# Three partition sums of the conditioning vectors, moved from the first feed-forward's down products into the second layer's norm

## The chip, the cores and the metric

The kernel runs on one core of one Trainium2 chip. The metric is the device time of one execution in microseconds. The kernel before takes 739.71 us (median of three runs, 738.93 to 741.12). A measurement of this kernel tells a difference of about 0.3% from no difference.

## What is computed

Two layers of a conditioned decoder trunk on 256 tokens of width 1024. Layer 0 has a native sparse attention mixer, layer 1 a latent attention mixer (MLA), and each is followed by a SwiGLU feed-forward of hidden width 2816. Ahead of every mixer and every feed-forward stands an RMS norm, and a conditioning vector `c` shifts, scales and gates each sub-layer:

```python
cond = jax.nn.silu(c)
for i in range(DEPTH):
    mod = cond @ ada_w[i] + ada_b[i]
    sh_m, sc_m, g_m, sh_f, sc_f, g_f = [t[:, None, :] for t in jnp.split(mod, 6, axis=-1)]
    hm = _rms(x, norm_mix[i]) * (1.0 + sc_m) + sh_m
    ...
    x = x + g_m * y.astype(x.dtype)
    hf = _rms(x, norm_ffn[i]) * (1.0 + sc_f) + sh_f
    x = x + g_f * _swiglu(hf, ffn_w_in[i], ffn_w_out[i])
```

The six vectors of each layer are numbered as segments 0 to 11 here: 0 to 5 are shift, scale and gate of layer 0's mixer and feed-forward, 6 to 11 those of layer 1. Segment 6 is the shift of layer 1's mixer, 7 its scale, 8 its gate, 9 the shift and 10 the scale of layer 1's feed-forward.

## The kernel before

Each engine has one program written out by hand, and semaphores hold them together. The names below are those of the code; line numbers are those of the kernel before.

**Weights.** All weights stream through a ring of four 1 MB slots (`raw`), loaded by SyncE's queue (`load`, line 552). ScalarE rounds each half slot to the matmul format (`high`, line 750, writes `w_hi`), VectorE forms the remainder (`low`, line 1099, writes `w_lo`), and TensorE (PE) makes three products of each pair (`three`, line 1781: lines 1783, 1784, 1785), so that the result has full precision. The ring's order is fixed; a slot's next load waits until VectorE is done with it, and ScalarE's next copy waits until PE is done with the slot four before.

**The first feed-forward.** Eleven units of up products (`FU`), each with its SiLU on ScalarE and gating on VectorE, and then the down products: `down_product` (line 2048) for 22 row blocks `k` of 128, each with 12 products of 512 columns. The last four blocks are made by output half and token tile, so that the residual can begin early.

**Conditioning.** Segments 0 and 1 are made at the start, 3 and 4 on PE during the first mixer. The other eight (`VEC_SEGS`, line 66) are made by VectorE: GpSimd loads `ada_w` in chunks of 128 rows into a ring of three (`supply`, line 672), and `ada_sum` (line 1172) adds each chunk, times its factor of `cond`, to one of four accumulators `acc` of 128 partitions x 1024. What is then left to do is a sum over the 128 partitions, which PE does. For a gate, `reduce_row` (line 1954) multiplies by a matrix of ones. For a shift or scale, `reduce_columns` (line 1945) makes eight products of 128 columns of `acc` as weights with one column of ones, into eight columns of a PSUM bank `sc[0]` or `sc[1]`; VectorE copies them to `ada_cols` (`ada_columns`, line 1198), and `modulation` (line 1212) makes the norm's scale of them with two small operations. Each fp32 product is recorded as two passes.

Before the change, segments 6 to 10 are reduced between products of the first feed-forward: `next_mods` (line 2315) has segment 6 ahead of the last up unit, `mixer_mods` (line 2322) has 7, 8, 9 and 10 behind down blocks 4, 7, 11 and 17. Each waits for its accumulator and for the copy of the one before.

**The norm of layer 1.** Behind the down products VectorE adds the gated result to the residual, ScalarE sums squares, and VectorE forms the root and writes the normalised rows to `scratch`. PE transposes them in five pieces (`x_batch`, line 1876), ScalarE applies scale and shift (`modulated`, line 800, through `scaled_high`, line 779), rounds to `st_hi`, and VectorE writes the remainder `st_lo` (`modulated`, line 1157). While PE waits for this, `norm_start` (line 1858) has it make idle products of 128 columns (`idle_into`, line 1853): 21 ahead of the first two pieces, 5 behind them. The in-projection of MLA follows, with 288 and then 384 columns, and then the key and value weights `mla_w_kv_b`.

**What else waits there.** GpSimd fills the padding rows of `q1_t` and `k1_t` with two DMAs of 64-column pieces (line 723). These tiles lie where the accumulators `acc` lay, and so lines 720 and 721 wait for the end of the down products and for the sum of segment 10. VectorE makes the position angles of MLA behind the norm (line 1619 on), and then the remainders of the in-projection's last four half slots (`low_to(KVB1)`, line 1647).

Of the kernel before, what the change touches and what calls it, by code (L numbers as in the profile page):

```python
# [21 lines left out]
ACT = mybir.ActivationFunctionType  # L22
# [3 lines left out]
P = 128  # L26
# [3 lines left out]
KD = D // P  # L30
# [24 lines left out]
NSEG = 12  # L55
RING = 4
DOWN_AHEAD = 3
IDLE_FIRST, IDLE_SECOND = (21, 21, 21), 5
IDLE_KEYS = (2, 6, 2)
IDLE_VALUES = 3  # L60
ARING = 3
# [1 line left out]
AQ = D // 4  # L63
EARLY = 2
PAD = 64
VEC_SEGS = (2, 5, 6, 7, 8, 9, 10, 11)
ADA_ORDER = (3, 4, 2, 5, 6, 7, 8, 9, 10, 11)
BLOCKS = D // AQ


# [10 lines left out]
DOWN0 = UP0 + 4 * FU  # L81
# [54 lines left out]
T_H1 = _batches(len(PIECES), "st")  # L136
# [8 lines left out]
T_HF1 = _batches(len(PIECES), "st")  # L145
# [8 lines left out]
def ada_at(seg):  # L154

    return ADA_ORDER.index(seg) + 1

# [35 lines left out]
def trunk(nc, x_in, c_in, positions, ada_w, ada_b, norm_mix, norm_ffn, ffn_w_in, ffn_w_out,  # L193
# [4 lines left out]
    with ctx:  # L198
# [34 lines left out]
        ada_cols = sb("ada_cols", [P, NSEG, KD], F32)  # L233
# [22 lines left out]
        sc = [ctx.enter_context(nc.psum_tensor(f"sc{n}", [P, 512], F32)) for n in range(2)]  # L256
# [91 lines left out]
        acc_summed = sem("acc_summed")  # L348
        ada_red = sem("ada_red")
        ada_out = sem("ada_out")  # L350
# [45 lines left out]

        block = ctx.enter_context(nc.Block())

        def at(i, first, stride):

            return first if i is None else i * stride + first
# [200 lines left out]
        def _(pool):  # L602
# [69 lines left out]
            def supply(seg, after_fourth=lambda: None):  # L672

                for kt in range(KD):
                    issue_next(place_of(seg) * KD + kt)
                    if kt == 3:
                        after_fourth()

            def prepare(seg):

                n = VEC_SEGS.index(seg)
                layer, s6 = divmod(seg, 6)
                link(nc.gpsimd.memset(acc[:, n % 4, :], 0.0))
                if n > 0:
                    pool.wait_ge(acc_bias, 16 * n)
                pool.dma_start(acc[0:1, n % 4, :],
                               ada_b[layer:layer + 1, s6 * D:(s6 + 1) * D]).then_inc(acc_bias, 16)
# [7 lines left out]
            prepare(5)  # L695
            supply(2)
            pool.wait_ge(o_steps, 8)
            prepare(6)
            prepare(7)
            supply(5)  # L700
            supply(6)

            def prepare_eighth():
                pool.wait_ge(ada_red, ada_at(2))
                prepare(8)

            def prepare_ninth():
                pool.wait_ge(ada_red, ada_at(5))
                prepare(9)

            supply(7, prepare_eighth)
            def prepare_tenth():
                pool.wait_ge(ada_red, ada_at(6))
                prepare(10)

            supply(8, prepare_ninth)
            supply(9, prepare_tenth)
            supply(10)

            pool.wait_ge(slot_used, IN1)  # L720
# [18 lines left out]
        def _(act):  # L739
# [60 lines left out]
            def modulated(norm, batch0, shift_seg):  # L800

                act.wait_ge(scales_ready, norm)
                for m, (k0, nk) in enumerate(PIECES):
                    scaled_high(batch0 + m, k0, nk, scale_cols[:, norm, k0:k0 + nk],
                                ada_cols[:, shift_seg, k0:k0 + nk])
# [105 lines left out]
            def before_norm(s, k, column_halves=False):  # L911

                if not column_halves:
                    high_to(s + 2)
                squares_of_x(k, 0)
                squares_of_x(k, 1, [0])
                high_to(s + 2)
                squares_of_x(k, 1, [1])  # L920
                high_to(s + 4)
# [67 lines left out]


            before_norm(DOWN0 + FK, 2, True)
            modulated(2, T_H1, 6)

            def latents(u, s_end, parts):
# [92 lines left out]
        def _(dve):  # L1087
# [17 lines left out]
            def low_to(n):  # L1105
                while made[0] < n:
                    low(made[0])
                    made[0] += 1
# [48 lines left out]
            def modulated(s):  # L1157

                low_to(s + 2)
                for m, (k0, nk) in enumerate(PIECES):  # L1160
                    scaled_low(k0, nk)
                    if 1 <= m < 3:
                        low_to(s + 2 + m)
# [34 lines left out]
            def ada_columns(seg):  # L1198
                dve.wait_ge(ada_red, ada_at(seg))
                if seg in VEC_SEGS:  # L1200
                    nc.vector.tensor_copy(ada_cols[:, seg, :], sc[seg % 2][:, 0:KD]).then_inc(ada_out, 1)
                else:
                    nc.vector.tensor_copy(ada_cols[:, seg, :].rearrange("p (j h) -> p j h", h=2),
                                          sc[place_of(seg) % 2][:, 256:512].rearrange(
                                              "p (h j r) -> p j h r", h=2, r=32)[:, :, :, 0]).then_inc(ada_out, 1)
# [6 lines left out]
            def modulation(norm, scale_seg):  # L1212

                dve.wait_ge(ada_out, ada_at(scale_seg))
                link(nc.vector.tensor_scalar(scale_cols[:, norm, :], ada_cols[:, scale_seg, :], 1.0, None,
                                             ALU.add))
                nc.vector.tensor_tensor(scale_cols[:, norm, :], scale_cols[:, norm, :],
                                        gain_cols[:, norm, :], ALU.mult).then_inc(scales_ready, 1)
# [359 lines left out]
            def first_sums(u):  # L1578

                if u == FU - 2:  # L1580
                    ada_row(5, 1)
                elif u == FU - 1:
                    ada_columns(6)

            feed_forward(UP0, DOWN0, U_UP0, T_HID0, lambda u: 4 if u in (4, 8) else 3, first_sums)
            for n in range(6 * KD - 3 * FU - 2):
                low_to(DOWN0 + 6 + n)
                ada_sum()
                if n == 2:
                    ada_columns(7)  # L1590
                elif n == 5:
                    ada_row(8, 0)
                elif n == 9:
                    ada_columns(9)
            low_to(DOWN0 + 21)
            ada_columns(10)
            low_to(DOWN0 + FK)
            modulation(2, 7)
            modulation(3, 10)
            update_x(U_DOWN0, 1, 0, (part_done, 2))  # L1600
            update_x(U_DOWN0 + 1, 1, 1, (slot_used, DOWN0 + FK), 3)
            low_to(DOWN0 + FK + 1)
# [1 line left out]

            normalise_x()
            modulated(IN1)

            dve.wait_ge(inv_ready, 1)
            two_pi = 2 * np.pi
# [168 lines left out]
        def _(pe):  # L1778
# [74 lines left out]
            def idle_into(bank, n):  # L1853

                for _ in range(n):
                    nc.tensor.matmul(bank[:, 0:P], ones[:], ident[:], start=True, stop=True)

            def norm_start(batch0, seg_read, n):

                pe.wait_ge(ada_out, ada_at(seg_read))  # L1860
                idle_into(sc[1], n)
                for m in range(2):
                    x_batch(batch0, m)
                idle_into(sc[1], IDLE_SECOND)

            def stationary(k):
                return [(st_hi[:, k, t * P:(t + 1) * P], st_lo[:, k, t * P:(t + 1) * P]) for t in range(T)]

# [7 lines left out]
            def x_batch(batch0, m):  # L1876

                k0, nk = (FIRST_PIECES if batch0 == T_H0 else PIECES)[m]
                if k0 in (0, KD // 2):

                    next_tokens()
                transposes(batch0 + m, [scratch[:, t * D + k * P:t * D + (k + 1) * P]
                                        for k in range(k0, k0 + nk) for t in range(T)])
# [56 lines left out]
            def wait_acc(seg):  # L1940
                pe.wait_ge(acc_summed, KD * (VEC_SEGS.index(seg) + 1))

                pe.wait_ge(ada_out, ada_at(seg) - 1)

            def reduce_columns(seg):

                wait_acc(seg)
                total = acc[:, VEC_SEGS.index(seg) % 4, :]
                for k in range(KD):
                    ins = nc.tensor.matmul(sc[seg % 2][:, k:k + 1], total[:, k * P:(k + 1) * P],  # L1950
                                           ones[:, 0:1], start=True, stop=True)
                ins.then_inc(ada_red, 1)

# [361 lines left out]
            def next_mods(u):  # L2315

                if u == FU - 2:
                    reduce_row(5)
                else:
                    reduce_columns(6)  # L2320

            def mixer_mods(k):

                if k == 4:
                    reduce_columns(7)
                elif k == 7:
                    reduce_row(8)
                elif k == 11:
                    reduce_columns(9)
                elif k == 17:  # L2330
                    reduce_columns(10)

            feed_forward(UP0, DOWN0, U_UP0, T_HID0, T_HF0, next_mods, mixer_mods)


            norm_start(T_H1, 10, IDLE_FIRST[1])
            unit(U_IN1, IN1, FOUR, KVL + ROT, stationary, st_wait(T_H1, x_batch))

            def latent_transposes(m):
# [77 lines left out]
                      lambda n, t: v_tok[:, t, n, :], prob1, prob1_t, mla_score, mla_value, heads_turned)  # L2417
            unit(U_OUT1, OUT1, FOUR, 512, stationary, st_wait(T_O1, mla_outputs))
            last_unit(U_OUT1 + 1, OUT1 + 4)
            norm_start(T_HF1, 10, IDLE_FIRST[2])  # L2420

            def last_mods(u):

# [28 lines left out]
```

## Time and profile before

| | before |
|---|---|
| median of three runs | 739.71 us |
| span of the profiled execution | 739.5 us |
| PE busy | 701.4 us (95%) |
| PE weight load busy | 576.6 us (78%) |
| VectorE busy | 530.6 us (72%) |
| ScalarE busy | 373.5 us (51%) |
| GpSimd busy | 89.6 us (12%) |
| mean granted PE clock | 0.996 |

Busy time is an average over stages with different limits. In the profile's names PE is TensorE, PEld its weight load, DVE VectorE, ACT ScalarE, POOL GpSimd and SP SyncE. The profiled execution is one run; its times are in microseconds from the span's start. Ends of PE's instructions are modelled, so the distance between starts tells more than a duration.

### The profile page before, as it was taken

The numbers are of one execution on the slowest core, as the hardware profiler recorded it, in microseconds if no ns is written. First come the engines' busy times: TensorE is split into PE (matmuls) and PEld (weight loads), VectorE is DVE, ScalarE is ACT, GpSimd is POOL, SyncE is SP. The second block draws the span as 40 slices with busy tenths as digits, with TensorE's granted clock in tenths as the row PEclk, the third lists the DMA queues.
The fourth block names the chain that finished last, engine by engine and source line by source line (L and its number), as shares of the span: only waits on it lengthen the run. The fifth ranks groups of instructions, "written<-read, shape, count | busy, mean of one in ns | idle before, by whom it ended". The sixth has DMA issues, their size and how long they took to land. (4 is left out here: it accounts for less than half of the span.)

```text
span 739.5 us, 10775 instructions
## 1 busy us (share of the span) xinstructions
PE 701.4 (95%) x3903; PEld 576.6 (78%) x3903; DVE 530.6 (72%) x998; ACT 373.5 (51%) x696; POOL 89.6 (12%) x175
## 2 busy tenths in 40 slices
PE   3799999998999999999999999889999999999997
PEld 2577778787878888878878887768888888878886
DVE  2346697999788889888786578978668754555544
ACT  2345566577437454444433379677565444444341
POOL 8020212000020111221211100600001000000000
PEclk9999999999999999999999999999999999999999
DMA  8997996032156999997788382601538766554621
GB/s 289 351 367 193 378 362 217 1 115 86 57 201 215 349 325 341 329 336 283 271 332 298 100 220 65 227 1 58 171 93 281 229 188 202 173 171 170 200 85 57
DMA packets 93742, 155.09 MB, mean 210 GB/s; under 512 B 5979, under 2 KB 68064, under 8 KB 93696
## 3 DMA queue, kind: packets, MB, share of 16 engines
q1 hardware_dynamic: 80768, 111.24, 45.6%
q0 software_dynamic: 12928, 43.24, 17.3%
q8 instruction: 28, 0.46, 0.2%
q14 instruction: 18, 0.15, 0.1%
HBM read 151.32 MB, written 1.05 MB: 206 GB/s over the span
## 5 line engine op out<-in xcount | busy, mean ns | idle before, releaser
L757 ACT ACTIVATE w_hi<-raw 128x1024 fp32r<-128x1024 f32 (+3 forms) x198 | 201.5, 1025 | 261.7 <-PE lin L1785 237.9
L1102 DVE TENSOR_TENSOR w_lo<-raw,w_hi 128x1024 fp32r<-128x1024 f32 (+3 forms) x198 | 233.3, 1186 | 117.9 <-ACT w_hi L757 117.5
L1783 PE MATMUL lin<-w_hi,st_hi 128*128 128x512 f32 (+2 forms) x568 | 226.3, 398 | 2.4 <-DVE w_lo L1102 2.0
L1785 PE MATMUL lin<-w_hi,st_lo 128*128 128x512 f32 (+2 forms) x568 | 219.2, 386 | 0.0
L1784 PE MATMUL lin<-w_lo,st_hi 128*128 128x512 f32 (+2 forms) x568 | 218.7, 385 | 0.0
L1783 PEld LDWEIGHTS lin<-w_hi,st_hi 128*128 128x128 f32 x568 | 107.3, 189 | 28.3 <-issue 6.2
L1785 PEld LDWEIGHTS lin<-w_hi,st_lo 128*128 128x128 f32 x568 | 107.3, 189 | 21.2
L1784 PEld LDWEIGHTS lin<-w_lo,st_hi 128*128 128x128 f32 x568 | 107.5, 189 | 19.4 <-issue 0.7
L613 POOL DMA_DIRECT2D ada_ring<-in_ada_w_dram x80 | 42.7, 534 | 378.6 <-DVE acc L1186 293.6
L1186 DVE SCALAR_TENSOR_TENSOR acc<-ada_ring,cond_b,acc 128x1024 f32<-128x1024 f32 x64 | 81.9, 1280 | 3.0 <-DMA ada_ring<-in_ada_w_dram 2.8
L1783 PE MATMUL lin<-w_hi,hid_hi 128*128 128x512 f32 x176 | 70.1, 398 | 0.0
L1785 PE MATMUL lin<-w_hi,hid_lo 128*128 128x512 f32 x176 | 69.0, 392 | 0.0
L1784 PE MATMUL lin<-w_lo,hid_hi 128*128 128x512 f32 x176 | 68.5, 389 | 0.0
L1785 PEld LDWEIGHTS lin<-w_hi,hid_lo 128*128 128x128 f32 x176 | 33.0, 188 | 7.7
L1784 PEld LDWEIGHTS lin<-w_lo,hid_hi 128*128 128x128 f32 x176 | 33.1, 188 | 7.3 <-issue 0.2
L1783 PEld LDWEIGHTS lin<-w_hi,hid_hi 128*128 128x128 f32 x176 | 33.1, 188 | 6.8 <-issue 0.2
L829 ACT ACTIVATE z<-z,nmax 128x128 f32<-128x128 f32 x64 | 28.4, 445 | 14.3 <-DVE nmax L1260 14.3
L794 ACT ACTIVATE tfull<-tp,ada_cols,scale_cols 128x256 f32<-128x256 f32 x32 | 16.6, 559 | 14.8 <-DVE scale_cols L1332 6.5
L1153 DVE TENSOR_TENSOR st_lo<-tfull,st_hi 128x512 fp32r<-128x512 f32 (+1 forms) x22 | 13.4, 607 | 12.8 <-ACT st_hi L797 12.6
L775 ACT ACTIVATE scratch<-x 128x512 f32<-128x512 f32 x16 | 10.0, 626 | 23.8 <-DVE x L1237 20.5
L1808 PE MATMUL tp<-ident,scratch 128*128 128x128 f32 x65 | 11.7, 307 | 9.5 <-DVE st_lo L1153 6.7
L1808 PE MATMUL tp<-ident,z 128*128 128x128 f32 x96 | 16.4, 281 | 3.4 <-ACT prob_t L837 3.4
(259 smaller groups left out, 853.0 us busy)
## 6 DMA issues: line engine op xcount, KB each, us to landing
raw<-in_ffn_w_in_dram SPq DMA_DIRECT2D x88, 512.0 KB, 5.2
ada_ring<-in_ada_w_dram POOLq DMA_DIRECT2D x80, 512.0 KB, 6.1
raw<-in_ffn_w_out_dram SPq DMA_DIRECT2D x22, 1024.0 KB, 5.3
raw<-in_nsa_w_in_dram SPq DMA_DIRECT2D x10, 1024.0 KB, 12.5
ada_first<-in_ada_w_dram SPq DMA_DIRECT2D x8, 1024.0 KB, 13.0
raw<-in_nsa_cmp_w_dram SPq DMA_DIRECT2D x4, 1024.0 KB, 8.5
raw<-in_nsa_w_out_dram SPq DMA_DIRECT2D x4, 1024.0 KB, 9.5
raw<-in_mla_w_out_dram SPq DMA_DIRECT2D x4, 1024.0 KB, 5.1
```

Source lines behind the costliest of these rows:

```text
L613: pool.dma_start(ada_ring[:, n % ARING, :], ada_source(a)).then_inc(ada_landed[n % ARING], 16)
L757: nc.scalar.activation(part_of(w_hi, s), raw_part(s), ACT.Copy).then_inc(hi_ready, 1)
L775: nc.scalar.activation(scratch[:, (2 * n + t) * 512:(2 * n + t + 1) * 512], x[:, t, 512 * n:512 * n + 512], ACT.Square, accum_out=stat[:, ...
L794: ins = nc.scalar.activation(dst, src, ACT.Identity, scale=scale[:, k:k + 1], bias=shift[:, k:k + 1])
L829: e = nc.scalar.activation(prob_b[:, n % 3, c0:c0 + w], prob_b[:, n % 3, c0:c0 + w], ACT.Exp, bias=nmax[:, n % 4, t:t + 1], scale=-1.0, ac ...
L1102: nc.vector.tensor_tensor(part_of(w_lo, s), raw_part(s), part_of(w_hi, s).bitcast(F32), ALU.subtract).then_inc(lo_ready, 1)
L1153: nc.vector.tensor_tensor(st_lo[:, k0:k0 + nk, :], tfull[:, m % 2, 0:nk * S].rearrange("p (k s) -> p k s", k=nk), st_hi[:, k0:k0 + nk, :]. ...
L1186: nc.vector.scalar_tensor_tensor(total, ada_ring[:, n % ARING, :], cond_b[:, kt, 0:1], total, ALU.mult, ALU.add).then_inc(acc_summed, 1)
L1783: nc.tensor.matmul(bank, a_h, w_h, start=first, stop=False)
L1784: nc.tensor.matmul(bank, a_h, w_l, start=False, stop=False)
L1785: return nc.tensor.matmul(bank, a_l, w_h, start=False, stop=last)
L1808: ins = nc.tensor.transpose(tp[batch % 2][0:rows, n * P:(n + 1) * P], src, ident[:])
```

## The change

The sums of segments 6, 9 and 10 leave the feed-forward. Segment 7 takes the place of 6 ahead of the last up unit, and the order in which segments are accumulated becomes 2, 5, 7, 8, 6, 9, 10, 11, with the same number of chunks at the same places. `norm_of_second_layer` takes the place of `norm_start` ahead of layer 1: sum 6, four idle products, sum 9, four idle products, two pieces of transposes, sum 10; the 21 and 5 idle products there go. The three sums have columns of their own in the two banks (`reduced_columns`) and no longer wait for the copy of the one before. ScalarE copies segment 6 ahead of its scaling. VectorE copies 9 and 10 and makes the scale of the next norm behind the last `st_lo`, ahead of the position angles. GpSimd's program keeps its form, with segments renamed; its wait for sum 10 ahead of the padding DMAs now means the sum in the norm.

```diff
-IDLE_FIRST, IDLE_SECOND = (21, 21, 21), 5
+IDLE_FIRST, IDLE_SECOND, IDLE_REDUCED = (21, 21), 5, 4
...
-VEC_SEGS = (2, 5, 6, 7, 8, 9, 10, 11)
-ADA_ORDER = (3, 4, 2, 5, 6, 7, 8, 9, 10, 11)
+VEC_SEGS = (2, 5, 7, 8, 6, 9, 10, 11)
+WAIT_SEGS = (6, 9, 10)
+ADA_ORDER = (3, 4, 2, 5, 7, 8, 6, 9, 10, 11)
...
+        def reduced_columns(seg):
+
+            if seg in WAIT_SEGS:
+                n = WAIT_SEGS.index(seg)
+                return sc[0][:, 0:KD] if n == 0 else sc[1][:, KD * n:KD * n + KD]
+            return sc[seg % 2][:, 0:KD]
...
             before_norm(DOWN0 + FK, 2, True)
+            act.wait_ge(ada_red, ada_at(6))
+            nc.scalar.activation(ada_cols[:, 6, :], reduced_columns(6), ACT.Copy).then_inc(ada_out, 1)
+            act.wait_ge(ada_out, ada_at(6))
             modulated(2, T_H1, 6)
...
                 elif u == FU - 1:
-                    ada_columns(6)
+                    ada_columns(7)
...
-                if n == 2:
-                    ada_columns(7)
-                elif n == 5:
+                if n == 5:
                     ada_row(8, 0)
-                elif n == 9:
-                    ada_columns(9)
-            low_to(DOWN0 + 21)
-            ada_columns(10)
             low_to(DOWN0 + FK)
             modulation(2, 7)
-            modulation(3, 10)
...
             modulated(IN1)
+            dve.wait_ge(ada_red, ada_at(10))
+            ada_columns(9)
+            ada_columns(10)
+            modulation(3, 10)
...
+            def norm_of_second_layer(n):
+
+                pe.wait_ge(ada_out, ada_at(8))
+                reduce_columns(6)
+                idle_into(sc[1][:, P:2 * P], n)
+                reduce_columns(9)
+                idle_into(sc[1][:, P:2 * P], n)
+                for m in range(2):
+                    x_batch(T_H1, m)
+                reduce_columns(10)
...
-                wait_acc(seg)
+                if seg in WAIT_SEGS:
+                    pe.wait_ge(acc_summed, KD * (VEC_SEGS.index(seg) + 1))
+                else:
+                    wait_acc(seg)
...
                 else:
-                    reduce_columns(6)
+                    reduce_columns(7)
...
-                if k == 4:
-                    reduce_columns(7)
-                elif k == 7:
+                if k == 7:
                     reduce_row(8)
-                elif k == 11:
-                    reduce_columns(9)
-                elif k == 17:
-                    reduce_columns(10)
...
-            norm_start(T_H1, 10, IDLE_FIRST[1])
+            norm_of_second_layer(IDLE_REDUCED)
```

## Rows read from the trace of the kernel before

**Rows 1.** Page, busy time and share; view of waits, 350 to 450 us.
```profile
PE 701.4 (95%) x3903; PEld 576.6 (78%) x3903; DVE 530.6 (72%) x998; ACT 373.5 (51%) x696; POOL 89.6 (12%) x175
...
ACT w_hi L757 <- PE lin L1785: 39.2, 20, 3.9
```

**Rows 2.** Timeline of PE around one sum (start, length, what).
```profile
383.71 0.39 PE L1785 MATMUL lin<-w_hi,hid_lo 128*128 128x512 f32 x1
...
389.89 0.39 PE L1785 MATMUL lin<-w_hi,hid_lo 128*128 128x512 f32 x1
390.12 1.84 PE L1950 MATMUL sc<-ones,acc 128*128 128x1 f32 x16
391.82 0.48 PE L1783 MATMUL lin<-w_hi,hid_hi 128*128 128x512 f32 x1
...
393.06 0.39 PE L1785 MATMUL lin<-w_hi,hid_lo 128*128 128x512 f32 x1
```

**Rows 3.** Timeline of PE, layer 1's norm and in-projection (in brackets idle before, releaser).
```profile
421.19 4.85 PE L1856 MATMUL sc<-ident,ones 128*128 128x128 f32 x42
426.71 0.66 PE L1808 MATMUL tp<-ident,scratch 128*128 128x128 f32 x4 [0.67 <-DVE scratch L1142]
427.20 1.28 PE L1856 MATMUL sc<-ident,ones 128*128 128x128 f32 x10
428.96 0.63 PE L1808 MATMUL tp<-ident,scratch 128*128 128x128 f32 x4 [0.48 <-DVE st_lo L1153]
...
437.42 0.34 PE L1783 MATMUL lin<-w_hi,st_hi 128*128 128x384 f32 x1
...
446.59 0.50 PE L1783 MATMUL lin<-w_hi,st_hi 128*128 128x512 f32 x1 [0.21 <-DVE st_lo L1153]
```

**Rows 4.** Timeline of ScalarE in the same stretch.
```profile
427.24 0.56 ACT L794 ACTIVATE tfull<-tp,ada_cols,scale_cols 128x256 f32<-128x256 f32 x1 [2.53 <-issue]
...
440.01 1.09 ACT L757 ACTIVATE w_hi<-raw 128x1024 fp32r<-128x1024 f32 x1
```

**Rows 5.** Timeline of VectorE: small operations in the down stage, then behind the norm.
```profile
410.27 0.17 DVE L1201 COPY ada_cols<-sc 128x8 f32<-128x8 f32 x1 [2.05 <-PE sc L1950]
...
411.49 0.17 DVE L1215 TENSOR_SCALAR scale_cols<-ada_cols 128x8 f32<-128x8 f32 x1
411.69 0.17 DVE L1217 TENSOR_TENSOR scale_cols<-scale_cols,vec_cols 128x8 f32<-128x8 f32 x1
...
435.18 0.16 DVE L1619 CAST stat<-pos_i 128x2 f32<-128x2 int32 x1
...
435.79 3.67 DVE L1102 TENSOR_TENSOR w_lo<-raw,w_hi 128x768 fp32r<-128x768 f32 x4
440.19 0.24 DVE L1115 TENSOR_SCALAR stat<-stat 128x2 f32<-128x2 f32 x2 [0.73 <-ACT proj L1006]
```

**Rows 6.** Timeline of GpSimd, the first padding DMA.
```profile
421.65 1.09 POOL L723 DMA_DIRECT2D q_t<-ident  x1 [19.70 <-PE lin L1785]
```

**Rows 7.** DMA view: 423 to 430, then 430 to 431, then 433 to 437 us.
```profile
q0 software_dynamic: 239, 0.91, 96.1%
...
raw<-in_mla_w_kv_b_dram SPq DMA_DIRECT2D x1, 1024.0 KB, 8.4
...
q0 software_dynamic: 29, 0.11, 81.0%
q1 hardware_dynamic: 6, 0.02, 10.9%
...
q1 hardware_dynamic: 343, 1.33, 92.6%
```

**Rows 8.** Windows: busy time of each engine, granted clock, DMA share, GB/s; then PE's timeline.
```profile
37.90:41.30 3.40, 3.40 (x11) 2.64 (x9) 0.16 (x1) 0.00 (x0) 0.00 (x0) 0.51 1.03 411
...
425.00:427.00 2.00, 1.33 (x13) 1.14 (x12) 1.86 (x8) 0.00 (x0) 0.00 (x0) 1.00 0.94 125
...
36.41 0.63 PE L1808 MATMUL tp<-ident,scratch 128*128 128x128 f32 x4 [2.35 <-DVE st_lo L1153]
```

More of the change, by code:

```diff
@@ L697, in _, with prepare_fifth, prepare_sixth, prepare_seventh @@
             pool.wait_ge(o_steps, 8)
-            prepare(6)
             prepare(7)
+            prepare(8)
             supply(5)
-            supply(6)
-            def prepare_eighth():
+            supply(7)
+            def prepare_fifth():
                 pool.wait_ge(ada_red, ada_at(2))
-                prepare(8)
-            def prepare_ninth():
+                prepare(6)
+            def prepare_sixth():
                 pool.wait_ge(ada_red, ada_at(5))
                 prepare(9)
-            supply(7, prepare_eighth)
-            def prepare_tenth():
-                pool.wait_ge(ada_red, ada_at(6))
+            def prepare_seventh():
+                pool.wait_ge(ada_red, ada_at(7))
                 prepare(10)
-            supply(8, prepare_ninth)
-            supply(9, prepare_tenth)
+            supply(8, prepare_fifth)
+            supply(6, prepare_sixth)
+            supply(9, prepare_seventh)
             supply(10)
@@ L1200, in ada_columns @@
                 if seg in VEC_SEGS:
-                    nc.vector.tensor_copy(ada_cols[:, seg, :], sc[seg % 2][:, 0:KD]).then_inc(ada_out, 1)
+                    nc.vector.tensor_copy(ada_cols[:, seg, :], reduced_columns(seg)).then_inc(ada_out, 1)
                 else:
@@ L1945, in reduce_columns @@
             def reduce_columns(seg):
-                wait_acc(seg)
+                if seg in WAIT_SEGS:
+                    pe.wait_ge(acc_summed, KD * (VEC_SEGS.index(seg) + 1))
+                else:
+                    wait_acc(seg)
                 total = acc[:, VEC_SEGS.index(seg) % 4, :]
+                columns = reduced_columns(seg)
                 for k in range(KD):
-                    ins = nc.tensor.matmul(sc[seg % 2][:, k:k + 1], total[:, k * P:(k + 1) * P],
+                    ins = nc.tensor.matmul(columns[:, k:k + 1], total[:, k * P:(k + 1) * P],
                                            ones[:, 0:1], start=True, stop=True)
@@ L2419, in _ @@
             last_unit(U_OUT1 + 1, OUT1 + 4)
-            norm_start(T_HF1, 10, IDLE_FIRST[2])
+            norm_start(T_HF1, 10, IDLE_FIRST[1])
             def last_mods(u):
```

## Prediction

> **What bounds the kernel now.** I read the page first: TensorE (PE) is busy for 95% of the span, every other engine for less [rows 1]. So I asked of each moved instruction whether PE has other work ready at that moment. In the first layer's down products it has: the timeline of PE shows one 128x512 product after another, with no idle time, and where a partition sum stands among them the next product starts later [rows 2]. The view of waits says the same from the other side: over these 100 us ScalarE's weight copies wait 39.2 us for PE, in 20 waits [rows 1], so the weights are there early and PE is late. In the second layer's norm it is the other way round. PE has nothing to do until VectorE has written the first normalised columns; its timeline there shows idle products, a gap that ends with VectorE's `scratch`, transposes, more idle products, and a gap that ends with `st_lo` [rows 3]. The stage is set by the chain residual, squares, root, normalise, transpose, scale, round, and PE only fills it. A microsecond of PE work taken out of the first stage is a microsecond won; put into the second it costs nothing until it overfills it.
>
> **What the removal gives.** Undisturbed, products follow each other every 0.229 us: from 383.71 to 389.89 there are 27 steps in 6.18 us. After 389.89 comes the sum of segment 9 (16 recorded passes, two for each of its 8 products), and the sixth 128x512 product behind it starts at 393.06; undisturbed it would be 389.89 + 6 x 0.229 = 391.26 [rows 2]. So one sum costs 1.80 us: 1.70 us until the next product starts, and 0.10 because the first products behind it are spaced wider. The other two sums that go show the same pattern of rows. The sum next to the last up unit stays: segment 7 takes the place of segment 6 there. Three sums leave: 3 x 1.80 = 5.40 us. What could eat this is a supply that becomes late when PE is faster. Weight copies wait for PE by several microseconds in the longest case (3.9, [rows 1]), and the order in which VectorE adds the `ada_w` chunks is kept, with only the names of segments exchanged; I charge nothing, and up to 1 us in the range.
>
> **What the norm pays before its first transposes.** The 42 idle passes start at 421.19; the first transpose starts at 426.71, after a gap of 0.67 us [rows 3]: there are 5.52 us to fill. Idle passes are 0.112 us apart: 42 of them take 4.85 us and ten take 1.28, so 32 take 3.57. I set the sum's passes at the same (16 of them end in 1.70 us, counted to the next product [rows 2]). The new filling is sum 6, 8 idle passes, sum 9, 8 idle passes: 48 x 0.112 = 5.4 us, where 42 took 4.7. It ends some 0.1 us before the normalised columns are there. Cost: 0, at most 0.2. What covers it is the normalisation, and it is nearly used up.
>
> **What it pays behind them.** Ten idle passes (427.20 to 428.48) are replaced by the 16 of sum 10: 427.20 + 16 x 0.112 = 428.99, where the transposes that follow now start at 428.96 after a gap of 0.48 us [rows 3]. That gap is filled to the last. I take 0.1 us, between 0 and 0.3, since ScalarE's scaling and all later pieces follow these transposes.
>
> **ScalarE** gets a wait for sum 6, a copy of 128x8 and a wait for itself, ahead of the norm's first scaling. Its first scaling starts at 427.24 after 2.53 us of idle time [rows 4]; sum 6 ends near 421.19 + 1.8 = 423. Such a copy takes 0.17 us on VectorE [rows 5]; on ScalarE it is not shown. Even twice that with its wait fits. Cost 0.
>
> **VectorE** loses two 128x8 copies and one pair of scale operations in the down stage, where it had time, and gets them behind the norm's last `st_lo`, with a wait for sum 10 that has ended 6 us before. Behind this wait stand the position angles at 435.18 and four weight remainders from 435.79 on, 3.67 us together [rows 5]. The new work is two copies of at most 0.17, 0.20 from the first scale operation to the second, and 0.17: at most 0.71 us, I take 0.6. The first remainder would then be ready at 435.79 + 0.92 + 0.6 = 437.31, and PE asks for it at 437.42 [rows 3]; the fourth still ends before VectorE's next wait at 440.19. Cost 0, at most 0.1, and the cover there is gone.
>
> **GpSimd** has an old wait for sum 10, followed by two DMAs that fill the padding rows of `q1_t` and `k1_t`. Now they are issued from 421.65 on, when the down products end [rows 6]; the wait will end behind sum 10, some 7.5 us later. This is what else moves. The padding itself is needed only for the scores. But its packets occupy the 16 DMA engines to 96% while moving 0.91 MB in 7 us [rows 7], so both together, 32 partitions of 16 KB each, need about 8 us. Now this lies in a stretch with no weight load. Then it falls on the two loads of `mla_w_kv_b`, the first of which is issued before 430. That load already waits behind the padding: 8.4 us to landing, and between 430 and 431 the padding has 81% of the engines, the load 10.9% [rows 7]. If the load, being first, is served first, nothing is late. If they alternate, it needs its own 3.1 us (1.33 MB in the 4 us after 433) and the 8 us of the padding, and lands near 442, where ScalarE asks for it at 440.01 [rows 4]. From there PE has until 446.59 for its first product with these weights [rows 3], which covers most of 2 us. I take 0.1, between 0 and 1.0.
>
> The Trainium skill has a rule that speaks against this part of the change: by "DMA: Bandwidth & Descriptors", section "Queues, rings and completion order", each DMA engine goes round-robin between the queues it has work for, a packet at a time. The rows from 430 to 431 look more like one queue being drained before the other. By the rule the sum would be that of rival C below, by the rows that of the forecast.
>
> **Sum.** -5.40 + 0.1 + 0.1 = -5.2 us. The profiled execution spans 739.5 us; the median of the three runs is 739.7, and the sum is small against both, so I take it from the median: 734.5 us. What is late next is still PE, in the same down products: 22 slots of 12 products at 0.229 us.
>
> **Rivals.**
> A: the clock falls once in the norm. The record has one stretch at the lower level (1.2 GHz), 37.9 to 41.3, granted 0.51; before it PE stood idle for 2.35 us [rows 8]. In this norm the idle gaps are at most 0.67 us and the clock is at 2.4 GHz throughout (425 to 427 granted 1.00). Against a fall: PE has no longer gaps than before, and the sums among the down products left the clock high. For it: there each sum stood alone among wide products, here three stand close together. A stretch of 3.4 us does 1.7 us of work; where PE has no slack left, one costs 1.7 and two cost 3.4: 736.2 to 737.9. Chance 0.14.
> B, on the other side: the clock falls early in the norm and stays low through it and the in-projection behind. Its place is the 16 us from the end of the down products to 437, its price half of the time at 1.2 GHz. It decides from 2 x 5.2 = 10.4 us on; a full 13 us would lose 6.5 and give 741. The only fall in the record lasted 3.4 us. Chance 0.05.
> C: padding and weight loads alternate, and the cover behind 440 and 437 is not enough: 1 us lost, 735.5. Chance 0.13.
> D: the change does not shorten the down stage as said, because with sums gone PE runs into late weights or late `ada_w` chunks: 1 to 4 us of the gain is given back, most likely two sums' worth, 738. Against it stand the waits of ScalarE for PE. Chance 0.06.
>
> **How the numbers follow.** The forecast has 0.62, with its own range of 733.8 to 735.2 (bounds above: 0 to 0.6 in the norm, 0 to 0.3 elsewhere). From 733.8 to 736.6 I also hold C and about half of A: 0.82. A measurement of this kernel tells about 0.3%, 2.2 us, from no change: faster means under 737.5. That holds the forecast, C, most of A and a little of D: 0.86; within 0.3%: 0.09; slower: 0.05, nearly all B.
>
> **What would show it.** Right: the down stage without three groups of 128x1 passes and 5.4 us shorter; from the end of the down products to the first transpose about the same 5.5 us as before, still released by `scratch`; clock at 1.00 there. The DMA view should show the padding from about 424 on (5.4 us earlier than 429), and ScalarE's first copy of `mla_w_kv_b` weights either still behind its own work (forecast) or ended by the DMA (C). Wrong: a granted clock under 1 between the end of the down products and the in-projection (A, B), transposes released late by PE's own queue, or products in the down stage that wait for `w_lo` (D).

## The result, and the profile after

The changed kernel takes 738.73 us (median of 20 runs, 733.24 to 742.52) where the kernel before takes 740.10 us beside it (20 runs, 738.41 to 743.17). The two medians are 1.4 us apart; the ratio on record, taken over all these runs, is 0.9972 with a 95% interval of 0.9960 to 0.9985, which is about 2.1 us faster (1.1 to 3.0). That is within the 0.3% that a measurement of this kernel tells from no difference; the forecast was 5.2 us. The profiled execution spans 737.6 us after 739.5 us.

Where the time went can be read stage by stage on the timeline of TensorE (PE). First the kernel before, the start of its down products (its other rows of this stage are [rows 2, 3]):

```profile
334.05 0.60 PE L2035 MATMUL tp<-ident,hid 128*128 128x128 f32 x4
```

Then the changed kernel (start, length, what; in brackets idle before and releaser):

```profile
333.42 0.60 PE L2058 MATMUL tp<-ident,hid 128*128 128x128 f32 x4
...
415.40 1.84 PE L1973 MATMUL sc<-ones,acc 128*128 128x1 f32 x16
417.10 1.14 PE L1864 MATMUL sc<-ident,ones 128*128 128x128 f32 x8
418.07 1.84 PE L1973 MATMUL sc<-ones,acc 128*128 128x1 f32 x16
419.78 1.82 PE L1864 MATMUL sc<-ident,ones 128*128 128x128 f32 x8
421.39 1.06 PE L1816 MATMUL tp<-ident,scratch 128*128 128x128 f32 x4
422.24 3.41 PE L1973 MATMUL sc<-ones,acc 128*128 128x1 f32 x16
425.52 1.09 PE L1816 MATMUL tp<-ident,scratch 128*128 128x128 f32 x4
...
435.45 0.41 PE L1791 MATMUL lin<-w_hi,st_hi 128*128 128x384 f32 x1
...
444.71 0.50 PE L1791 MATMUL lin<-w_hi,st_hi 128*128 128x512 f32 x1 [0.23 <-DVE st_lo L1164]
```

| stage of the profiled execution | before, us | after, us | difference |
|---|---|---|---|
| start of the down stage | 334.05 | 333.42 | -0.63 |
| down products, to the first pass behind them | 87.14 | 81.98 | -5.16 |
| norm, to the first transpose | 5.52 | 5.99 | +0.47 |
| first transpose to the first 128x512 product of the key/value weights | 19.88 | 23.32 | +3.44 |

The sum of the differences is -1.88 us, as the spans have it. The 0.63 us ahead of the down stage are not read as a gain: in the profiles of the changed kernel and of its variants, which have the same program up to there, this stage starts anywhere from 332.47 to 335.92 us. The down stage gave nearly what was forecast. It is the norm and the projection behind it that gave 3.9 us back, and the rows show in what way: sum 6 and the idle passes behind it take 1.84 and 1.14 us, and from about 420 on the same kinds of work take longer, 1.82 for the eight idle passes, 1.06 for four transposes (0.66 in [rows 3]), 3.41 for sum 10. The windows of the changed kernel (busy time of PE, weight load, VectorE, ScalarE, GpSimd, then granted clock, DMA share, GB/s) have the reason:

```profile
415.40:418.00 2.60, 2.60 (x25) 2.60 (x24) 2.21 (x5) 1.73 (x5) 0.00 (x0) 1.00 0.00 0
418.00:420.00 2.00, 2.00 (x21) 2.00 (x20) 1.65 (x11) 0.98 (x3) 0.00 (x0) 1.00 0.00 0
420.10:422.20 2.10, 2.10 (x12) 2.10 (x11) 2.10 (x5) 0.00 (x1) 0.00 (x0) 0.50 0.00 0
422.20:425.50 3.30, 3.30 (x18) 3.30 (x17) 1.63 (x4) 1.85 (x4) 0.00 (x0) 0.50 0.53 161
...
428.00:430.20 2.20, 2.20 (x12) 2.18 (x11) 1.36 (x2) 1.56 (x4) 0.52 (x1) 0.50 0.98 147
430.30:435.00 4.70, 4.70 (x38) 4.70 (x37) 2.98 (x10) 4.29 (x7) 0.00 (x0) 1.00 0.98 141
```

The granted clock is at the lower of its two levels (1.2 GHz; the upper is 2.4) from 420.05 to 430.29 us. In the kernel before it was 1.00 at this place [rows 8]. PE was not idle ahead of the fall: it is recorded busy for all of the 4.6 us from 415.40 to 420.00. ScalarE, which in [rows 4] stood idle for 2.53 us ahead of its first scaling, now waits there for PE's late transposes for 3.22 us and again for 2.54 us later, and VectorE waits behind ScalarE:

```profile
418.82 0.15 ACT L1001 ACTIVATE ada_cols<-sc 128x8 f32<-128x8 f32 x1
422.20 0.56 ACT L802 ACTIVATE tfull<-tp,ada_cols,scale_cols 128x256 f32<-128x256 f32 x1 [3.22 <-PE tp L1816]
...
426.65 1.02 ACT L802 ACTIVATE tfull<-tp,ada_cols,scale_cols 128x256 f32<-128x256 f32 x2 [2.54 <-PE tp L1816]
```

The rest of the page hardly moved. PE is busy for the same time with 36 instructions fewer ([rows 1]: 701.4 us, 3903), which is itself a sign that the ones left took longer, and ScalarE's weight copies still wait for PE (39.2 us before):

```profile
PE 701.7 (95%) x3867; PEld 577.5 (78%) x3867; DVE 529.7 (72%) x997; ACT 373.6 (51%) x697; POOL 89.3 (12%) x175
...
ACT w_hi L765 <- PE lin L1793: 36.1, 21, 3.9
```

The range of 733.24 to 742.52 goes with the clock: the four executions with a mean granted clock of 0.997 or more took 733.24 to 738.15 us, the sixteen at 0.994 or less 737.44 to 742.52. A fall of 10.24 us to half the clock takes 0.007 off the mean of a span of 737.6 us (an estimate from these numbers), so the four had no room for one.

### The profile page after: what moved, and what is told of

The parts are those of the page before. It is cut to its first block and busy times, and to the rows that moved or that the text cites. A ratio compares the mean times of both kernels' runs of the same rounds, so it can differ in the third digit from the quotient of the medians.

```text
span 737.6 us, 10703 instructions
## 1 busy us (share of the span) xinstructions
PE 701.7 (95%) x3867; PEld 577.5 (78%) x3867; DVE 529.7 (72%) x997; ACT 373.6 (51%) x697; POOL 89.3 (12%) x175
```

## Experiments

**Theory 1:** the clock falls because passes of one column (the sums) took the place of passes of 128 columns (the idle products). **Theory 2:** it falls there for another reason. **Theory 3:** late transposes and the padding transfers cost the time, and the clock only goes along.

**Wide sums.** The passes are kept in number and place, only their width changes. Product k writes 128 equal columns from place k on; the next one overwrites all but the first.

```diff
-                    ins = nc.tensor.matmul(columns[:, k:k + 1], total[:, k * P:(k + 1) * P],
-                                           ones[:, 0:1], start=True, stop=True)
+                    ins = nc.tensor.matmul(columns[:, first + k:first + k + n], total[:, k * P:(k + 1) * P],
+                                           ones[:, 0:n], start=True, stop=True)
```

Here n is 128 for segments 6, 9 and 10, `first` is the place of the segment's first column, and `columns` is the whole bank.

> The three sums in the norm are made with 128 columns of ones in place of one: product k writes 128 columns from place k on, the next product overwrites all but the first of them, so the same column sums are left. Same number of passes (48 before the first transposes' end is 32 of sums and 16 idle). Theory 1 (the granted clock falls because passes of one column took the place of passes of 128 columns): no record at 1.2 GHz between 415 and 431 us, first 128x512 kv product some 5 us earlier than before, 734.5 us (ratio to before 0.993). Theory 2 (the clock falls in the norm for another reason, for instance the order of the work or the time at which the norm comes): as the changed kernel, 738.7 us, ratio 0.997, clock at 0.50 from about 420 to 430 us. Theory 3 (it is the late transposes and the padding transfers that cost, the clock only goes along): clock 1.00 but still 737 to 739 us.

Measured: 735.71 us (733.78 to 737.07), ratio 0.9925 (0.9906 to 0.9945), 5.6 us faster than before. Its PE timeline and windows:

```profile
415.20 1.95 PE L1975 MATMUL sc<-ones,acc 128*128 128x128 f32 x16
416.98 1.06 PE L1864 MATMUL sc<-ident,ones 128*128 128x128 f32 x8
417.87 1.95 PE L1975 MATMUL sc<-ones,acc 128*128 128x128 f32 x16
419.66 1.06 PE L1864 MATMUL sc<-ident,ones 128*128 128x128 f32 x8
420.72 0.65 PE L1816 MATMUL tp<-ident,scratch 128*128 128x128 f32 x4
421.21 1.95 PE L1975 MATMUL sc<-ones,acc 128*128 128x128 f32 x16
423.06 0.63 PE L1816 MATMUL tp<-ident,scratch 128*128 128x128 f32 x4
...
440.77 0.50 PE L1791 MATMUL lin<-w_hi,st_hi 128*128 128x512 f32 x1 [0.21 <-DVE st_lo L1164]
```

```profile
415.20:418.00 2.80, 2.80 (x27) 2.80 (x26) 2.38 (x6) 1.93 (x5) 0.00 (x0) 1.00 0.00 0
418.00:420.70 2.70, 2.70 (x25) 2.52 (x23) 2.39 (x12) 0.77 (x3) 0.00 (x0) 1.00 0.00 0
...
424.00:430.00 6.00, 5.44 (x43) 5.23 (x42) 3.69 (x10) 5.90 (x11) 2.00 (x2) 1.00 1.02 244
```

A wide sum takes 1.78 us to the next pass (415.20 to 416.98), a narrow one 1.70: the 128 columns are nearly free here. The clock stays at 1.00, and the norm is 5.52 us again. PE's busy time in the first two windows is complete here as it was in the changed kernel; only the width differs. Theory 1 stands and theory 2 falls. Theory 3 falls too: the padding transfers run here as well, and with the clock at 1.00 the lost time is back.

**The kernel before with narrow idle products.** The reverse test moves no sum.

```diff
-                    nc.tensor.matmul(bank[:, 0:P], ones[:], ident[:], start=True, stop=True)
+                    nc.tensor.matmul(bank[:, 0:cols], ones[:], ident[:, 0:cols], start=True, stop=True)
...
-            norm_start(T_H1, 10, IDLE_FIRST[1])
+            norm_start(T_H1, 10, IDLE_FIRST[1], 1)
```

> The kernel before, with the idle products of the second layer's norm (21 ahead of the first transposes, 5 behind the second) made one column wide; no sum is moved. Theory 1: the granted clock falls in that norm as it does in the changed kernel, for some 3 to 10 us, and the time goes up by 1.5 to 5 us, to 742 to 745 us (ratio 1.002 to 1.007). Theory 2 and theory 3: no fall, 740 us, ratio 1.000.

Measured: 743.18 us (741.51 to 747.21), ratio 1.0030 (1.0013 to 1.0047), slower by about 2.2 us. PE's timeline, then a window:

```profile
421.24 5.29 PE L1856 MATMUL sc<-ident,ones 128*128 128x1 f32 x42
426.76 1.12 PE L1808 MATMUL tp<-ident,scratch 128*128 128x128 f32 x4 [0.23 <-DVE scratch L1142]
427.67 2.13 PE L1856 MATMUL sc<-ident,ones 128*128 128x1 f32 x10
```

```profile
425.30:429.00 3.70, 3.48 (x18) 3.39 (x18) 3.17 (x9) 1.43 (x3) 0.00 (x0) 0.50 0.96 128
```

The clock fell at 425.26, when most of the norm was over, and was back at 435.50 us. The norm is 5.52 us as before; from the first transpose to the first 128x512 product it is 22.49 us instead of 19.88, 2.6 us more. Nine of its eleven executions have a mean clock of 0.993 or less. So the width of the filling alone makes the clock fall, without any sum.

**Only sum 10 narrow.** The sums of 6 and 9 are wide (`n = P if seg in (6, 9) else 1`).

> As the run with wide sums, but the sum of segment 10, between the second transposes and the first products, has one column again. Theory 1 with the sums of 6 and 9 as the cause (the fall came at 420.05 us, ahead of sum 10): clock 1.00 and 734.5 us, ratio 0.993. Theory 1 with any narrow stretch of 1.8 us enough: the clock falls later, at some 422 to 425 us, and the time is between 735.5 and 738.7 us. Theory 2: as the changed kernel, 738.7 us.

Measured: 735.12 us (734.88 to 735.63), ratio 0.9919 (0.9902 to 0.9937). One narrow sum behind the transposes did no harm: 5.53 us to the first transpose and 20.09 from there to the first 128x512 product, all at 1.00. It is the best of all versions here, level with the wide sums, whose interval overlaps.

**Sums cut to one product.** Each moved sum keeps its first product and leaves out seven of its eight columns, so its result is not the reference's; idle products fill the place. What is left is the gain of the down stage.

```diff
-                for k in range(KD):
+                for k in range(1 if seg in WAIT_SEGS else KD):
...
-                idle_into(sc[1][:, P:2 * P], n)
+                idle_into(sc[1][:, P:2 * P], 10)
                 reduce_columns(9)
-                idle_into(sc[1][:, P:2 * P], n)
+                idle_into(sc[1][:, P:2 * P], 9)
...
                 reduce_columns(10)
+                idle_into(sc[1][:, P:2 * P], IDLE_SECOND - 1)
```

> The changed kernel with each of the three moved sums cut to its first product (seven of eight columns are left out, so the modulation that they feed is not the reference's), and idle products filled up to the counts of the kernel before (1 + 10 + 1 + 9 ahead of the transposes, 1 + 4 behind). It shows what the down stage alone gives back when the norm is as it was before. Theory 1: 3 sums x 1.80 = 5.4 us less than before, clock 1.00 in the norm, 734.4 us, ratio 0.9927. If the gain of the down stage is given back by a wait elsewhere (late weights, padding): 736 to 739 us with the clock at 1.00.

Measured: 736.30 us (735.24 to 737.43), ratio 0.9932 (0.9914 to 0.9949). The down stage is 81.74 us (from 333.86 to 415.60), 5.40 less than 87.14; the norm is 5.51 us at 1.00. With three whole wide sums in the norm the time is not longer than this (0.9925), and from the end of the down products to the first 128x512 product it takes 25.57 us there and 25.58 here: their place in the norm is free, as long as the clock holds.

**Which narrow sum?** In two runs one sum ahead of the transposes is narrow and the others are wide: first 6 (`seg in (9, 10)` wide), then 9 (`seg in (6, 10)` wide).

> Sums 9 and 10 with 128 columns, the sum of segment 6 with one column as in the changed kernel. Theory 1a (two narrow sums with eight idle passes between them are what lets the granted clock fall; one alone does not, as the narrow sums in the down stage and the narrow sum 10 in the run with 6 and 9 wide do not): clock 1.00 in the norm, 735.1 to 735.7 us, ratio 0.992. Theory 1b (any narrow sum just ahead of the transposes is enough): the clock falls to 0.50 between 418 and 426 us and the time is 737 to 739 us.

> Sums 6 and 10 with 128 columns, the sum of segment 9 with one column. Theory 1a: clock 1.00 in the norm, 735.1 to 735.7 us, ratio 0.992. Theory 1b: clock at 0.50 after the first transposes, 737 to 739 us.

Measured: 735.78 us, ratio 0.9934 (0.9917 to 0.9952), and 736.24 us, ratio 0.9934 (0.9916 to 0.9952). In both the clock is 1.00 through the norm, 5.52 us to the first transpose and 20.09 from there to the first 128x512 product. Either narrow sum alone is harmless; the falls in the norm were seen where both were narrow.

**More idle products between narrow sums.** `IDLE_REDUCED` goes from 4 to 8.

> The changed kernel (all three sums with one column) with eight idle products in place of four behind each of the two sums ahead of the transposes: 16 more passes of about 0.112 us, 1.8 us, which come after the 5.5 us in which VectorE prepares the tokens, so the transposes start 1.8 us late whatever the clock. Theory 1: if the added passes of 128 columns keep the clock at 1.00, 735.5 + 1.8 = 737.3 us; if they do not, 738.7 us plus up to 3.6 us (16 passes at either level). Theory 2 (another cause than the columns): 738.7 + 1.8 us or more, and the clock falls as in the changed kernel. In no theory is it below 737 us.

Measured: 738.07 us (737.14 to 739.58), ratio 0.9954 (0.9939 to 0.9969). The clock is 1.00 from 417.65 to 430 us, and the transposes come when PE has done its passes:

```profile
417.65 1.84 PE L1973 MATMUL sc<-ones,acc 128*128 128x1 f32 x16
419.36 2.03 PE L1864 MATMUL sc<-ident,ones 128*128 128x128 f32 x16
...
424.80 0.60 PE L1816 MATMUL tp<-ident,scratch 128*128 128x128 f32 x4
```

The norm is 7.15 us, 1.63 longer. Wide passes between the narrow sums keep the clock too, at the price of the passes themselves.

Each of these profiles is one execution. The mean clocks of the others agree with them: in the five runs with all sums wide, with 6 and 9 wide, with only 6 narrow, with only 9 narrow and with more idle products, none of 29 executions is under 0.995, while 16 of the 20 of the changed kernel are at 0.994 or less. (A low mean alone does not say where the fall lies: the profile with cut sums has 0.992 with the norm at 1.00.)

**Only sum 10 wide.** The sums of 6 and 9 are narrow (`seg in (10,)` wide).

> Only the sum of segment 10, behind the second transposes, has 128 columns; those of 6 and 9 have one, as in the changed kernel. Theory 1a: the clock falls ahead of sum 10 as in the changed kernel (there at 420.05 us), so widening sum 10 comes too late: 738 to 739 us, ratio 0.997. If sum 10 is what tips it: clock 1.00, 735.5 us.

Measured: 737.62 us (734.37 to 740.25), ratio 0.9938 (0.9916 to 0.9961), so this run does not separate the two cases by its time. Its profile does: the clock falls at 419.74, ahead of sum 10, and is back at 426.56, after 6.8 us instead of 10.2. The profiled execution is the slowest of the six, 740.25 us; it has another 3.4 us at 0.50 from 467.52 on, so its span is not the price of the fall in the norm. Its windows in the norm:

```profile
419.80:423.00 3.20, 3.20 (x16) 3.20 (x17) 3.03 (x10) 0.00 (x0) 0.00 (x0) 0.50 0.00 0
423.00:426.50 3.50, 3.50 (x18) 3.50 (x18) 1.14 (x4) 1.85 (x4) 0.00 (x0) 0.50 0.64 160
426.60:430.00 3.40, 3.02 (x25) 2.79 (x24) 1.01 (x3) 2.33 (x5) 2.14 (x2) 1.00 0.47 163
```

Two of its six executions show a mean clock of 0.999 or more and took 734.37 and 734.68 us. Their clock leaves no room for such a fall. Why it spares some executions, here as with the changed kernel, no run here tells.

## Why the prediction was wrong

**The step that failed** is the clock in the norm. The forecast's sum has no term for it: it takes sums and idle products as equal filling at 0.112 us a pass and asks for a clock of 1.00. What the runs showed in its place is a fall to 0.50 for 10.24 us, caused by one-column passes where 128-column passes had been. In the prediction's terms it is the weight and the size of rival A that were wrong. The text named the condition ("there each sum stood alone among wide products, here three stand close together"), but gave it 0.14, because PE has no longer gaps than before and the sums among the down products left the clock high. Both statements are true, and neither decides. The gap ahead of the fall in [rows 8] was read as its cause for this norm too; here the clock fell with PE recorded busy without a break. And the row of a lone sum [rows 2] spoke for one narrow sum: the runs with 6 or 9 narrow alone bear it out, and two with eight idle passes between them are another case. The sign of being wrong that the prediction names for this, a granted clock under 1 in this stretch, came. The size: A priced one or two stretches of 3.4 us at 1.7 us each; the profiled fall lasts 10.24 us. It costs 29.31 - 25.57 = 3.7 us from the end of the down products to the first 128x512 product, against the run with wide sums. By the ratios, 0.9972 against 0.9925, it is about 3.5 us of the median. The stretch in [rows 8] is also not the only one in the record, as A and B have it: the profile of the kernel before is at 0.50 again from 737.58 us to its end, where PE has no work left. That second stretch says nothing of the norm.

**B's mechanism, at 0.05, came nearly in full, and its sign did not.** B asked for 10.4 us at 1.2 GHz to use up the gain; 10.24 us came, and 1.9 us of gain remained in the profiled execution. Half of the time as a price is too much: the first part of the fall lies on idle passes that wait for VectorE anyway (+0.47 us in the norm), and further on PE waits for its operands at the higher level too (0.56 of the 6 us from 424 to 430 in the run with wide sums).

**The down stage** was right: 5.40 us forecast, 5.40 in the runs with wide and with cut sums (81.74 us in both), and 5.16 in the changed kernel's profile, where the missing 0.24 us stay unexplained. D did not come.

**The norm ahead of the transposes** was right at 2.4 GHz: 48 passes were to fit into 5.52 us, and with wide sums, which are even 0.08 us longer each, they do (5.52). The slack was as thin as stated: at 1.2 GHz the same passes overfill it.

**Behind the first transposes** 0.1 us was forecast for sum 10; with wide sums the second transposes come 2.34 us behind the first (2.25 in [rows 3]), so 0.09. The size was right, the reason was not: with sum 10 cut to one product it is also 2.34, released by `st_lo`, and ScalarE's first scaling starts 0.62 us after the first transpose (0.61 with wide sums), where it was 0.53 [rows 3, 4]. These 0.08 to 0.09 us most likely come with ScalarE's part, which was priced at nothing and which that run keeps; no run leaves it out. Its copy itself, 0.15 us at 418.82, is hidden.

**VectorE** was right: in the changed kernel the copies and the scale stand behind the last `st_lo`, 0.56 us until the position angles (433.18 to 433.74), and its wait for `proj` shrinks from 0.73 [rows 5] to 0.28 us:

```profile
433.18 0.23 DVE L1212 COPY ada_cols<-sc 128x8 f32<-128x8 f32 x2
...
433.74 0.16 DVE L1627 CAST stat<-pos_i 128x2 f32<-128x2 int32 x1
...
438.19 0.24 DVE L1126 TENSOR_SCALAR stat<-stat 128x2 f32<-128x2 f32 x2 [0.28 <-ACT proj L1017]
```

**The padding (C)** cost nothing, and it was as late as forecast where the clock held: with wide sums GpSimd issues it at 423.84 us (forecast about 424; [rows 6] 421.65; 426.34 in the changed kernel), behind the first load of `mla_w_kv_b` at 422.15. GpSimd's and SyncE's timeline of that run, then its DMA view from 424 to 428 and from 428 to 432 us, then ScalarE's copy of the second load:

```profile
423.84 1.08 POOL L731 DMA_DIRECT2D q_t<-ident  x1 [24.71 <-PE sc L1975]
...
422.15 5.05 SPq L592 DMA_DIRECT2D raw<-in_mla_w_kv_b_dram  x2
```

```profile
q1 hardware_dynamic: 242, 0.93, 69.4%
q0 software_dynamic: 53, 0.22, 32.0%
...
raw<-in_mla_w_kv_b_dram SPq DMA_DIRECT2D x1, 1024.0 KB, 11.6
...
q0 software_dynamic: 166, 0.61, 102.8%
q1 hardware_dynamic: 4, 0.01, 1.4%
```

```profile
439.90 1.04 ACT L765 ACTIVATE w_hi<-raw 128x1024 fp32r<-128x1024 f32 x1
```

The first load lands 7.5 us after its issue, ahead of the padding as the forecast had it. The second load (the second of the two at 422.15, issued by 427.20) takes 11.6 us and so lands before 439; ScalarE copies it at 439.90, straight behind its own work, with no wait. The cover was some 1 us, which the forecast had not worked out for this load. As to the rule of the Trainium skill that the prediction cites ("DMA: Bandwidth & Descriptors", section "Queues, rings and completion order"), that each engine goes round-robin between the queues it has work for: the two queues did share the engines from 424 to 428, 69% to 32%, but from 428 to 432, with the second load issued and not landed, the padding's queue had them nearly alone, 102.8% to 1.4%. The measurement decides, and it is not turn and turn about there; no row shows why. It changed no time.

## What to carry to other kernels

Work that replaces idle products takes over their second duty: besides filling the time, they kept the clock up here. Before such an exchange, compare the width of the passes, not only their count and time, and try whether a small product can be widened: here a sum with 128 columns in place of one took 0.08 us longer and gave the same result. And where a stage is filled to the last 0.1 us, a price worked out at one clock level needs its twin at the other.

## What the runs showed that was not expected

PE can be recorded busy throughout and still lose its clock: 4.6 us of 4.6 busy ahead of the fall in the changed kernel. The Trainium skill, "TensorE: Matmul & The Clock Gate", Part 1, has the clock follow how busy PE has been of late. The rows say that the profile's busy time, which rests on modelled ends, is not the measure by which this can be read: the same 48 passes at nearly the same pitch (a sum takes 1.78 or 1.70 us) hold 1.00 when the 32 of the sums have 128 columns and fall to 0.50 when they have one.

The loss does not add up sum by sum: one narrow sum ahead of the transposes, in either place, cost nothing that these runs tell (0.9934 both times, against 0.9925 with all wide), all three cost about 3.5 us. And how long a fall lasted went with what came behind it: 10.24 us in the profile with sum 10 narrow, 6.8 us with sum 10 wide, one profile each.
